# Two of three projection tiles of the short convolution by seven block products of halves

### What does this kernel compute?

```
SC_WIDTH, SC_KERNEL = D_MODEL, 3          # 1024, 3
proj = h @ w_in                           # h: 512 x 1024
z, xbc, dt, sc_b, sc_c, sc_h, gate_a, gate_b = split(proj)
u = causal_depthwise_conv(sc_c * sc_h, sc_conv_w)
y_b = (sc_b * u) @ w_sc_out
```

### Which lines change?

The tiles of sc_c and sc_h are computed together. Their weights are seen as a matrix of 2 x 2 blocks (two column tiles, two halves of the model width), the activations as 2 x 2 blocks (two halves of the model width, two halves of the tokens). Seven products of blocks (4 steps of 128 x 128 by 256 tokens each) stand in for eight. VectorE forms four differences of the activations once (`short_t`), four sums of the weights per unit (`short_s`), and puts the four corners together from the products with seven additions. ScalarE copies only the first product (256 columns). The tile of sc_b is computed as before, but first in the unit, in another PSUM bank. The unit's order on VectorE is: weight sums, modulation, corners, convolution.

```diff
+SHORT_BANKS = dict(p1=(0, 0), p2=(0, 1), p6=(1, 0), p5=(1, 1), p7=(2, 0), p3=(2, 1), p4=(3, 0))
+SHORT_V = dict(s12=1, s34=2, u2=3, c11=4, u4=5, c22=6, u3=7, c12=8, c21=9, v=10)
+SHORT_N = len(SHORT_V)
...
+        short_t = [view(R, 8192 + 1024 * i, 4, 2 * P) for i in range(4)]
+        short_s = [view(R, 6144 + 512 * i, 4, P) for i in range(4)]
...
+            def short_pair(j, u):
+
+                (a11, a12), (a21, a22) = short_blocks(u)
+                s1, s2, s3, s4 = short_s
+                t1, t2, t3, t4 = short_t
+
+                def product(p, weights, tokens):
+                    for k in range(4):
+                        last = mm(short_product(p), weights[:, k, :], tokens[:, k, :], start=(k == 0), stop=(k == 3))
+                    return last
+
+                pe.wait_ge(sem("short_v"), j * SHORT_N + (SHORT_N + SHORT_V["c11"]))
+                product("p1", a11, hT_block(0, 0))
+                product("p2", a12, hT_block(1, 0)).then_inc(sem("short_p"), 1)
+                pe.wait_ge(*short_v(j, "s12"))
+                product("p6", s2, t2)
+                product("p5", s1, t1).then_inc(sem("short_p"), 1)
+                pe.wait_ge(*short_v(j, "s34"))
+                product("p7", s3, t3)
+                product("p3", s4, hT_block(1, 1)).then_inc(sem("short_p"), 1)
+                spent(product("p4", a22, t4), "short", u)
+
             with pe.Fori(0, 4) as i:
                 for u in range(2):
                     have("short", u, i)
                     pe.wait_ge(sem("short_free"), i * 2 + (u + 1))
                     pe.wait_ge(sem("ada_free"), i * 2 + (u + ADA_SHORT["free"] - 1))
                     ada_columns(ADA_SHORT, ADA_S, i * 2 + u, 6 + u)
-                    for n in (1, 2, 0):
-                        if n == 2 and u == 1:
-                            pe.wait_ge(sem("decay_v"), DECAY_V["dt_abs"])
-                        w = unit("short", u, 1024 * n, KD, P)
-                        for k in range(KD):
-                            last = mm(ps[:, 3 * u + n, :], w[:, k, :], hT[:, k, :],
-                                      start=(k == 0), stop=(k == KD - 1))
-                        if n:
-                            last.then_inc(sem("short_p"), 1)
-                    spent(last, "short", u)
+                    if u == 1:
+                        pe.wait_ge(sem("decay_v"), DECAY_V["dt_abs"])
+                    w = unit("short", u, 0, KD, P)
+                    for k in range(KD):
+                        mm(ps[:, 4 + u, :], w[:, k, :], hT[:, k, :], start=(k == 0), stop=(k == KD - 1))
+                    short_pair(i * 2 + u, u)
...
-            pe.wait_ge(sem("short_free"), 2 + 7)
+            pe.wait_ge(*short_v(7, "u4"))
             ssd_x_in(0, 0)
             ssd_x_in(0, 1)
...
+            dve.wait_ge(sem("hT_a"), TT * TURN_A[0])
+            dve.wait_ge(sem("hT_d"), TT * TURN_D[0])
+            link(V.tensor_tensor(short_t[0], hT_block(0, 1), hT_block(0, 0), ALU.subtract))
+            link(V.tensor_tensor(short_t[1], hT_block(1, 1), short_t[0], ALU.subtract))
+            link.mark(V.tensor_tensor(short_t[2], hT_block(1, 1), hT_block(0, 1), ALU.subtract))
+            link(V.tensor_tensor(short_t[3], hT_block(1, 0), short_t[1], ALU.subtract))
...
+            def short_sums(i, u):
+
+                (a11, a12), (a21, a22) = short_blocks(u)
+                s1, s2, s3, s4 = short_s
+                dve.wait_ge(landed[ring.slot("short", u)], ring.full("short", u, i))
+                link(V.tensor_tensor(s1, a21, a22, ALU.add))
+                link(V.tensor_tensor(s2, s1, a11, ALU.subtract))
+                dve.sem_inc(sem("short_v"), 1)
+                link.mark(V.tensor_tensor(s3, a11, a21, ALU.subtract))
+                link(V.tensor_tensor(s4, a12, s2, ALU.subtract))
+                dve.sem_inc(sem("short_v"), 1)
+
+            def short_corners(i, u):
+
+                j = i * 2 + u
+                c11, c12 = [sc_c[:, u, 2 * P * c:2 * P * (c + 1)] for c in range(2)]
+                c21, c22 = [sc_u[:, u, 2 * P * c:2 * P * (c + 1)] for c in range(2)]
+
+                def add(into, p, to):
+                    V.tensor_tensor(into, short_product(p), to, ALU.add).then_inc(sem("short_v"), 1)
+
+                dve.wait_ge(sem("short_c"), j + 1)
+                dve.wait_ge(sem("short_p"), j * 3 + 2)
+                add(c21, "p6", c11)
+                dve.wait_ge(*short_v(j, "u2"))
+                add(c11, "p2", c11)
+                add(c12, "p5", c21)
+                dve.wait_ge(*short_v(j, "u4"))
+                dve.wait_ge(sem("short_p"), j * 3 + 3)
+                add(c22, "p7", c12)
+                add(c21, "p7", c21)
+                dve.wait_ge(*short_v(j, "u3"))
+                add(c12, "p3", c12)
+                dve.wait_ge(used[ring.slot("short", u)], ring.free("short", u, i) + 1)
+                add(c21, "p4", c21)
+                dve.wait_ge(*short_v(j, "c21"))
+
             with dve.Fori(0, 4) as i:
...
                 for u in range(2):
+                    short_sums(i, u)
                     take_columns(ADA_SHORT, ADA_S, i * 2 + u, 6 + u)
                     weigh_chunks(ADA_SHORT, ADA_S, i, u, adas[0])
...
+                    short_corners(i, u)
+                    link(V.tensor_tensor(sc_v[:, u, :], sc_c[:, u, :], sc_u[:, u, :], ALU.mult))
```

More of the change, by code:

```diff
@@ L523, in blocks_of, with short_blocks, short_product, short_v @@
             return [[w[:, 4 * k:4 * k + 4, c + r * P:c + (r + 1) * P] for k in range(2)] for r in range(2)]
+        def short_blocks(u):
+            w = [unit("short", u, 1024 * (1 + r), KD, P) for r in range(2)]
+            return [[v[:, 4 * k:4 * k + 4, :] for k in range(2)] for v in w]
+        def short_product(p):
+            bank, half = SHORT_BANKS[p]
+            return ps[:, bank, 2 * P * half:2 * P * (half + 1)]
+        def short_v(j, event):
+            return sem("short_v"), j * SHORT_N + (2 * SHORT_N + SHORT_V[event])
         def hT_block(k, c, lo=0, hi=2 * P):
@@ L1883, in _ @@
                 for u in range(2):
-                    act.wait_ge(sem("short_p"), i * 4 + (2 * u + 1))
-                    act.wait_ge(sem("short_v"), i * 2 + (u + 1))
-                    A(sc_c[:, u, :], ps[:, 3 * u + 1, :], ACT.Copy).then_inc(sem("short_c"), 1)
+                    act.wait_ge(sem("short_p"), i * 6 + (3 * u + 1))
+                    act.wait_ge(sem("short_v"), i * (2 * SHORT_N) + SHORT_N * (u + 1))
+                    A(sc_c[:, u, 0:2 * P], short_product("p1"), ACT.Copy).then_inc(sem("short_c"), 1)
             def mod_row():
@@ L2339, in _ @@
             link = Link(dve, sem("dve_link"))
-            for name, n in (("ada_free", 1), ("ada_sum", ADA_ROWS), ("short_free", 2), ("short_v", 2), ("merge_free", 2), ("merge_used", 2),
+            for name, n in (("ada_free", 1), ("ada_sum", ADA_ROWS), ("short_free", 2), ("short_v", 2 * SHORT_N), ("merge_free", 2), ("merge_used", 2),
                             *AHEAD.items(),
@@ L2478, in _ @@
             link(V.tensor_copy(dts[:, DSK, :, :], row(dskip)))
+            def short_sums(i, u):
[29 more added lines that the diff above has]
+                dve.wait_ge(*short_v(j, "c21"))
             with dve.Fori(0, 4) as i:
-                link.enter(i, 8 + 2 + ADA_S * KD)
+                link.enter(i, 8 + 2 + 8 + ADA_S * KD)
                 for u in range(2):
+                    short_sums(i, u)
                     take_columns(ADA_SHORT, ADA_S, i * 2 + u, 6 + u)
@@ L2486, in _ @@
                     w = [sc_w[:, n, bass.ds(j, 1)] for n in range(3)]
-                    dve.wait_ge(sem("short_p"), i * 4 + (2 * u + 2))
-                    dve.wait_ge(sem("short_c"), i * 2 + (u + 1))
-                    link(V.tensor_tensor(sc_v[:, u, :], sc_c[:, u, :], ps[:, 3 * u + 2, :], ALU.mult))
+                    short_corners(i, u)
+                    link(V.tensor_tensor(sc_v[:, u, :], sc_c[:, u, :], sc_u[:, u, :], ALU.mult))
                     dve.sem_inc(sem("short_v"), 1)
@@ L2494, in _ @@
                                                     sc_u[:, u, s:], ALU.mult, ALU.add))
-                    dve.wait_ge(used[ring.slot("short", u)], ring.free("short", u, i) + 1)
-                    V.tensor_tensor(scuT[:, bass.ds(j, 1), :], sc_u[:, u, :], ps[:, 3 * u, :],
+                    V.tensor_tensor(scuT[:, bass.ds(j, 1), :], sc_u[:, u, :], ps[:, 4 + u, :],
                                     ALU.mult).then_inc(sem("short_free"), 1)
```

### What does the profiler show before the change?

One profiled execution on the slowest core, in us unless ns is written; L12 is line 12 of the kernel. 1 busy time (PEld: TensorE's weight loads), 2 busy tenths in 40 slices (PEclk: granted clock), 3 DMA queues, 4 the chain that ended last, 5 costly groups with the idle time before them and its releaser, 6 DMA issues. The chain is left out here.

```text
span 3287.2 us, 38152 instructions
## 1 busy us (share of the span) xinstructions
PE 3104.3 (94%) x12042; PEld 1696.6 (52%) x12043; DVE 1768.4 (54%) x3771; ACT 566.6 (17%) x1289; POOL 242.1 (7%) x377
## 2 busy tenths in 40 slices
PE   7999999999998888979998998899999899899998
PEld 3445666644447333323333534478744566488643
DVE  5447676574557432424443567565667333465667
ACT  1002222210011111212221215410000233200000
POOL 1000000011100211212222100000000000000000
PEclk9999999999998999989999999999999999899999
DMA  7573132388643698897986611122244224022343
GB/s 238 167 218 97 58 100 77 101 290 252 221 172 135 259 355 336 353 364 291 357 341 224 225 51 52 39 78 96 103 179 147 85 69 128 26 97 103 128 172 110
DMA packets 270688, 566.44 MB, mean 172 GB/s; under 512 B 27017, under 2 KB 162820, under 8 KB 245994
## 3 DMA queue, kind: packets, MB, share of 16 engines
q1 hardware_dynamic: 213712, 413.72, 35.6%
q0 software_dynamic: 46992, 140.37, 12.3%
q10 hardware_dynamic: 9866, 10.82, 1.0%
HBM read 554.15 MB, written 36.83 MB: 180 GB/s over the span
## 5 line engine op out<-in xcount | busy, mean ns | idle before, releaser
L1366 PE MATMUL ps<-WR,hT 128*64 x832 | 387.0, 620 | 60.5 <-DVEq L2986 32.7
L1367 PE MATMUL ps<-WR,hT 128*64 128x512 f32 x832 | 387.0, 620 | 0.0
L1770 PE MATMUL ps<-WR 128*128 128x512 f32 x784 | 337.4, 592 | 1.0 <-DVEq L3214 0.7
L1366 PEld LDWEIGHTS ps<-WR,hT 128*64 128x64 f32 x832 | 117.5, 143 | 315.0 <-issue 315.0
L2983 DVE COPY WR<-WR 128x1024 f32 x208 | 131.2, 693 | 229.0 <-SPq L681 170.1
L1770 PEld LDWEIGHTS ps<-WR 128*128 128x128 f32 x784 | 148.6, 190 | 189.0 <-issue 186.1
L1064 PE MATMUL ps<-hT,WR 128*128 128x512 f32 x512 | 223.9, 593 | 0.6 <-DVE WR L2526 0.6
L1729 PE MATMUL ps<-WR 128*128 128x256 f32 x960 | 217.0, 379 | 0.0
L1729 PEld LDWEIGHTS ps<-WR 128*128 128x128 f32 x960 | 182.4, 190 | 24.8
L1387 PE MATMUL ps<-WR 128*64 x416 | 189.5, 598 | 2.8 <-DVEq L2996 1.8
L1388 PE MATMUL ps<-WR 128*64 128x512 f32 x416 | 189.6, 598 | 0.0
(11 more groups left out here) (427 smaller groups left out, 4560.8 us busy)
## 6 DMA issues: line engine op xcount, KB each, us to landing
WR<-in_w_gate SPq DMA_DIRECT2D x64, 1024.0 KB
WR<-in_w_up SPq DMA_DIRECT2D x64, 1024.0 KB
WR<-in_w_down SPq DMA_DIRECT2D x64, 1024.0 KB, 10.2
WR<-in_mlp_w SPq DMA_DIRECT2D x56, 1024.0 KB, 6.5
WR<-in_mlp_w SPq DMA_DIRECT2D x20, 2048.0 KB, 7.6
xr<-in_ada_w POOLq DMA_DIRECT2D x32, 1024.0 KB, 5.7
WR<-in_w_in SPq DMA_DIRECT2D x56, 512.0 KB, 6.9
xr<-in_w_ada POOLq DMA_DIRECT2D x16, 1024.0 KB, 5.6
```

The lines of the kernel that those rows point to most:

```text
L1366: mm(out[0:HALF], xT[u][:, k, 0:HALF], wa[:, :, k, :], start=(k == 0), stop=(k == KD - 1))
L1367: last = mm(out[HALF:P], xT[u][:, k, HALF:P], wb[:, :, k, :], start=(k == 0), stop=(k == KD - 1))
L1770: return mm(ps[:, bank, :], rows, weights, start=(row == 0), stop=(row == PAST[phase] - 1))
```

### How fast was the old version?

| | |
|---|---|
| time, median of 3 runs | 3288.42 us (3283.77 to 3289.96) |
| time of the profiled execution | 3288.83 us |
| its span | 3287.2 us |
| TensorE (PE) busy | 3104.3 us, 94% |
| VectorE (DVE) busy | 1768.4 us, 54% |
| ScalarE (ACT) busy | 566.6 us, 17% |
| mean granted clock of TensorE | 0.973 of full speed |
| first matmul of the short convolution, of its second unit, first of the SSD projections | 56.35, 77.84, 227.49 us |

### What happened to the run time?

The kernel needs nearly the same time, 0.26% less.

The changed kernel took 3278.27 us (median of 11 runs, 3274.01 to 3282.13) against 3286.41 us for the kernel before (median of 11, 3283.72 to 3291.91). The ratio is 0.9974 with a 95% interval of 0.9965 to 0.9982, so it is 8.1 us faster by the medians (6 to 11.5 by the interval). The 3288.42 us named for the kernel before is the median of the first three of its eleven runs. The profiled execution took 3278.84 us, its span is 3277.2 us, and the granted clock is 0.973 in both traces.

The account below looks back on a forecast made before the run. TensorE was taken to set the time in the short-convolution stage. A saving of 12 us less 1 us for the first unit's wait gave 11 us, less a little for later stages: 3278 us, 8 times in 10 between 3272 and 3286.

Parts of the forecast that it names:

- TensorE bounds the stage: Short-convolution projections: TensorE runs from 56.35 us on without a gap and sets the time, while VectorE waits for it in every unit.
- 32 long instructions for 56 short ones save 1.6 us per unit, 12 to 12.5 us in all: TensorE, short convolution: per unit, 13.9 us of 512-column instructions give way to 12.3 us of 256-column ones, over eight units.
- VectorE's added work stays hidden from the second unit on: Short convolution: some 6 us added to about 9.6 per unit of about 20; weight sums come some 3 us early.
- The first unit pays 1 us: Start of the short convolution: token differences delay the first two weight sums to 67.7 us; TensorE needs them at 66.7.
- The gain goes through to the end: After the short convolution: TensorE's own progress asks for SSD weights, so 11 us, less a little, reaches the end.
- The way to the other side: Stage end: full DMA engines land first SSD weights no earlier, the gain is lost, near 3291 us; no separate chance given.

### Why was the prediction nearly right, and where it was not?

**Outcome and main cause.** The kernel became 8.1 us faster (3286.41 to 3278.27 us), because seven products of 256 columns take TensorE less time than the two tiles of 512 columns that they replace, in a stage where TensorE hardly ever waits (0.4 us after the change, never before): the stage shrank from 171.14 to 158.63 us. With the last product made twice, so eight products, and all else as changed, the stage was back at 171.80 us and the kernel 13.6 us slower than with seven (3289.23 against 3275.63 us, the later code at the same place in both). Of the 12.5 us, about 4.5 were given back 850 us later: the change moved the code behind it by 102 instructions, and at that place the first jump of TensorE's queue over the body of the expert loop took 3.55 us instead of 0.37, and the empty turns behind it took 1.0 us each instead of 0.76.

**TensorE bounds the stage: right.** It was said to run without a gap; it was busy 158.23 of 158.63 us after the change.

**32 long instructions for 56 short ones save 1.6 us per unit, 12 to 12.5 us in all: right in kind, the lower figure a little too low.** A unit took 19.85 us in the changed kernel and 21.49 us before, so it is 1.65 us, 13.2 us for eight. The sum was lowered from 12.5 to 12 because long instructions start closer together (0.430 us) than busy time divided by the count says (0.434). The short ones do too (0.216 us against 0.220), and with both corrected the saving grows to 1.66 us per unit.

**VectorE's added work stays hidden from the second unit on: right.** It was put at about 16 us in a unit of 20, with some 3 us to spare for the weight sums; it was busy 16.5 us in the second unit and 14.7 us in the third, of 19.85 us each, with 3.1 us to spare.

**The first unit pays 1 us: right in kind, over by half.** The weight sums ended at 67.3 instead of 67.7 us and TensorE was ready at 67.0 instead of 66.7, so the wait was 0.40 us as the profile counts it (at 0.216 us from start to start the next product was due at 66.85 and came at 67.41 us, 0.56 late); the first unit in all took 20.52 us, 0.68 more than the next. In a second trace of the same kernel it took 20.16 us. The stage thus gained 12.5 us, not 11.

**The gain goes through to the end, "less a little for later stages": this step failed.** It was argued from the weights of the next stage, which TensorE's own progress asks for, and as far as data and weights go it held: the gain was still 12.5 us at the first expert product. What it did not look at is that a change also moves all code behind it. TensorE's queue grew by 102 instructions ahead of the expert loop, and the first jump over that loop's body went from 0.37 to 3.55 us. In the kernel before, with a block of 102 instructions at the start that is jumped over and no other change, that jump took 3.70 us and the kernel 3292.43 instead of 3287.63 us; in the changed kernel, with such a block that moves the later code on to 256 instructions past its old place, the jump took 0.35 us and the kernel 3275.63 instead of 3280.08 us. In all three traces with the long jump (two of the changed kernel, one of the kernel before with its code moved) a transfer of instructions starts inside it, and in the three with the short jump none does. The Trainium skill's page "Runtime: NRT & Kernel Launch", section "Instruction fetch mechanics", has instructions fetched in blocks of 256 and a far branch waiting for its block; that moving by 256 restored the short jump, and moving by 102 lost it, agrees with that. Which block was waited for is not shown.

**The way to the other side, that full DMA engines hold up the first SSD weights and the gain is lost: it did not come.** The DMA engines were full at the end of the changed stage too (share 1.07 from 176 to 217 us), but the first SSD projection started with no idle time behind the last product, 12.4 us earlier than before.

The predicted 3278 us against the measured 3278.27 owes much to chance. The forecast was a gain of 10.4 us from 3288.42, the median of three runs; the gain was 8.1 us, from a kernel before that took 2.0 us less, 3286.41, over eleven. Within the gain, the saving was taken too small, the wait of the first unit too large, and the later loss too small, which offset each other in part. With the later code where it does no harm the change is worth 12 us (3287.63 to 3275.63 us, measured with the code moved on to 256).

### What carries over to other kernels?

Where an engine is busy without a gap and the additions fit beside it on another, seven block products for eight pay the product left out: here 13.2 us of TensorE's time in eight units, against 48.7 us more of VectorE's, which was waiting anyway. A change also moves all code behind it; where a program has loops whose bodies are jumped over, look at the longest branch of the queue in both traces before you explain a few microseconds by the work. A block that never runs, of as many instructions as the change added, put into the kernel before, measures that share; the same block in the changed kernel, at a length that moves the code elsewhere, tells it from the block's own cost.

### What did the runs show that was not expected?

The same branch took 0.35 to 0.37 us in three kernels and 3.4 to 3.7 us in three traces with the code 102 instructions further on, although the instructions of the loop are the same. By the medians, kernels that do the same work differed by 4.8 us (3287.63 and 3292.43) and 4.5 us (3275.63 and 3280.08). That is more than half of what this change gained. A turn of that loop with its body runs 299 instructions on TensorE's queue, and once the loop was running, no transfer of instructions came until it ended, from 1082.4 to 1761.0 us in the kernel before.
